# Neighbourhood attention's first head loaded inside the Fourier stage, Fourier products on split operands, second token pass begun in the recurrence

**Trace summary.** One profiled execution on the slowest core, in us unless ns is written; L12 is line 12 of the kernel. 1 busy time (PEld: TensorE's weight loads), 2 busy tenths in 40 slices (PEclk: granted clock), 3 DMA queues, 4 the chain that ended last, 5 costly groups with the idle time before them and its releaser, 6 DMA issues. The chain is left out here.

```text
span 3688.3 us, 39648 instructions
## 1 busy us (share of the span) xinstructions
PE 3255.6 (88%) x14595; PEld 2487.9 (67%) x14595; DVE 1459.1 (40%) x2529; ACT 885.4 (24%) x1437; POOL 797.4 (22%) x841
## 2 busy tenths in 40 slices
PE   4949999899997999966798599799999895999799
PEld 2737888688885666643598488677888533666587
DVE  0023333313312667667654122287100123777533
ACT  1022221211111333332222233332011101444400
POOL 2043222211111212154343422111111001000121
PEclk7679999999997999967899699899999997999899
DMA  5333232412225235033100466422321217666365
GB/s 173 116 130 102 90 103 86 168 57 83 69 80 135 55 76 119 18 99 80 40 11 15 149 187 186 163 94 100 103 79 70 91 44 156 137 153 137 84 194 148
DMA packets 312452, 385.36 MB, mean 104 GB/s; under 512 B 86408, under 2 KB 244217, under 8 KB 297721
## 3 DMA queue, kind: packets, MB, share of 16 engines
q1 hardware_dynamic: 287876, 377.23, 35.6%
q10 hardware_dynamic: 24416, 6.05, 0.9%
HBM read 247.56 MB, written 135.66 MB: 104 GB/s over the span
## 5 line engine op out<-in xcount | busy, mean ns | idle before, releaser
L614 PE MATMUL f_psum_out<-f_x_high,f_w_high 128*128 128x512 f32 x1440 | 566.2, 393 | 29.9 <-DVE f_x_low L597 25.5
L614 PE MATMUL f_psum_out<-f_x_low,f_w_high 128*128 128x512 f32 x1440 | 562.1, 390 | 0.0
L614 PE MATMUL f_psum_out<-f_x_high,f_w_low 128*128 128x512 f32 x1440 | 561.9, 390 | 0.0
L614 PEld LDWEIGHTS f_psum_out<-f_x_high,f_w_high 128*128 128x128 f32 x1440 | 271.5, 189 | 90.2 <-issue 16.4
L614 PEld LDWEIGHTS f_psum_out<-f_x_low,f_w_high 128*128 128x128 f32 x1440 | 271.5, 189 | 57.5 <-issue 1.7
L614 PEld LDWEIGHTS f_psum_out<-f_x_high,f_w_low 128*128 128x128 f32 x1440 | 271.4, 189 | 56.6
L1351 PE MATMUL nbr_psum_o<-nbr_probT,nbr_v 128*128 128x512 f32 (+3 forms) x576 | 236.0, 491 | 0.3 <-ACT nbr_probT L1402 0.3
L484 PE MATMUL p_psum_proj<-p_w_high,p_h_high 128*128 128x512 f32 x512 | 208.0, 406 | 19.7 <-POOL p_w_low L299 11.3
L605 POOL CAST f_w_high<-f_w 128x1024 fp32r<-128x1024 f32 x45 | 46.8, 1040 | 765.8 <-PE f_psum_out L614 549.4
L484 PE MATMUL p_psum_proj<-p_w_low,p_h_high 128*128 128x512 f32 x512 | 202.4, 395 | 0.0
L484 PE MATMUL p_psum_proj<-p_w_high,p_h_low 128*128 128x512 f32 x512 | 202.0, 394 | 0.0
(11 more groups left out here) (544 smaller groups left out, 6218.5 us busy)
## 6 DMA issues: line engine op xcount, KB each, us to landing
f_w<-in_w_fm SPq DMA_DIRECT2D x45, 512.0 KB, 5.7
ada_w<-in_w_ada SPq DMA_DIRECT2D x6, 2048.0 KB, 17.3
scratch_qkmT<-p_qkT_out SPq DMA_DIRECT2D x32, 384.0 KB, 4.7
scratch_z1T<-f_out SPq DMA_DIRECT2D x10, 1024.0 KB, 4.8
p_z<-scratch_z1T SPq DMA_DIRECT2D x16, 640.0 KB, 6.0
p_xt<-in_x SPq DMA_DIRECT2D x16, 512.0 KB, 3.9
p_staging<-in_w_tok SPq DMA_DIRECT2D x8, 1024.0 KB, 5.6
scratch_hT<-p_h_slot SPq DMA_DIRECT2D x16, 512.0 KB, 3.2
```

The source lines that it names most:

```text
L614: last = nc.tensor.matmul(self.p_out[b][:, at], self.w_parts[b][w_part][:, k, :], self.x_parts[x_part][:, k, at], start=(k == 0 and i == 0 ...
```

**Starting point.**

| | before |
|---|---|
| time, median of 3 runs | 3691.78 us (3689.17 to 3693.16) |
| profiled execution, its own time | 3691.31 us |
| its span in the trace | 3688.3 us |
| TensorE busy (PE) | 3255.6 us, 88% of the span |
| VectorE (DVE) busy | 1459.1 us, 40% |
| ScalarE (ACT) busy | 885.4 us, 24% |
| GpSimd (POOL) busy | 797.4 us, 22% |
| mean granted clock of TensorE | 0.92 of full speed |

**Task.**

```python
def hybrid_layer(x, mem, norm_g, w_in, w_out, ...):
    h = rms_norm(x, norm_g)
    proj = h @ w_in
    ...
    branches = [(ya, a_z), (yb, b_z), (yc, c_z), (yd, d_z), (ym, m_z)]
    mixed = jnp.concatenate([y.astype(x.dtype) * jax.nn.silu(z) for y, z in branches], axis=-1)
    return x + mixed @ w_out

def rwkv7_time_mix(r, w_lo, k, v, a_lo, ...):
    ...
    kk = to_heads(k * k_k)
    kk = kk / jnp.maximum(jnp.linalg.norm(kk, axis=-1, keepdims=True), 1e-12)
    ...

def _fourier(u, w_four):
    b, l, _ = u.shape
    ug = u.reshape(b, l, F_GROUPS, F_GROUP_DIM).astype(jnp.float32)
    y = jnp.real(jnp.fft.fft2(ug, axes=(1, 3))) * ((l * F_GROUP_DIM) ** -0.5)
    y = y.reshape(b, l, F_WIDTH).astype(u.dtype)
    return y @ w_four

def _neighbourhood_attention(q, k, v, kc, vc, rel_bias):
    ...
    s_loc = jnp.einsum('brqhd,brkhd->bhrqk', qg, k_rows, preferred_element_type=jnp.float32) * scale
    s_loc = jnp.where(mask[None, None, None], s_loc + bias[None], NEG_INF)
    s_ctx = jnp.einsum('brqhd,bkhd->bhrqk', qg, kc, preferred_element_type=jnp.float32) * scale
    p = jax.nn.softmax(jnp.concatenate([s_loc, s_ctx], axis=-1), axis=-1).astype(v.dtype)
    ...

def second_block(x, c, ctx, ...):
    ...
        f_out = _fourier(fx_in, w_four[l]) * jax.nn.silu(fx_gate)
        na_out = _neighbourhood_attention(qx, kx, vx, kc, vc, rel_bias[l]) * jax.nn.silu(nx_gate)
        x_new = x + g_x * (jnp.concatenate([f_out, na_out], axis=-1) @ w_out[l])
    ...
```

**Change tried.** The Fourier stage splits its operands (folds, channel matrix, kept results, tables) into high and low halves and makes three fp32r products of each; the folds' memory is given to the neighbourhood attention's first head once the folding is over, and that head's keys, queries and bias tables are loaded while the Fourier outputs are computed. The second token pass gets its first tile and its first two weight blocks loaded during the recurrence; the subtraction for its odd weight blocks goes from GpSimd to VectorE, and tile 1 is gated and split behind the fourth weight block. The inverse norm of RWKV's keys is a square root and a reciprocal in place of a power on GpSimd. The host's Fourier tables change only in layout. The diff, cut to its core; lines that are only "..." mark what is left out, and blank lines are dropped:

```diff
     def on_gpsimd(pool):
         yield -3
+        if tables:
+            tables.blank(pool, 1)
         for ap, value in ((raw(ones[:]), 1.0), *fills):
             nc.gpsimd.memset(ap, value)
             pool.drain()
...
         if plan.parts > 1:
             nc.gpsimd.memset(tops[:], -3e38)
         pool.drain().then_inc(ones_ready, 1)
-        if tables:
-            tables.blank(pool)
         if tri:
             for dst, sign in ((tri_q, 1), (tri_k, -1)):
...
         ph.close()
-def tile_pass_2(nc, d, g):
-    ph = Phase(nc, "p2")
+class SecondPass:
+    MB = 5 * GW // P
+    def __init__(self, nc, d):
+        self.d, self.ph, self.early = d, Phase(nc, "p2"), Early(nc, "p2")
+        sb, sem = self.early.sb, self.ph.sem
+        self.staging = [sb(f"staging{b}", [P, DM]) for b in range(2)]
+        self.y, self.yT, self.z = sb("y", [P, 6 * P]), sb("yT", [P, 4, P]), sb("z", [P, 12, P])
+        self.yz_in, self.w_in = sem("yz_in"), [sem(f"w{b}_in") for b in range(2)]
+    def load_yz(self, sp, i):
+        sp.dma_start(self.y[:], tile_of(self.d["y1"], i)).then_inc(self.yz_in, 16)
+        sp.dma_start(self.yT[:], cols_of(self.d["y1T"], i)).then_inc(self.yz_in, 16)
+        sp.dma_start(self.z[:, 0:self.MB], cols_of(self.d["z1T"], i)).then_inc(self.yz_in, 16)
+    def load_w(self, sp, k):
+        sp.dma_start(self.staging[k % 2][:], self.d["w_out1"][k * P:(k + 1) * P, :]).then_inc(self.w_in[k % 2], 16)
...
                     move(i - 1)
             sp.sem_inc(slot_stored, 16)
-            load_yz(0)
-            for k in range(2):
-                load_w(k)
             load_x(0, 0)
             sp.wait_ge(gated[0], 1)
-            load_yz(1)
+            begun.load_yz(sp, 1)
             for k in range(2, MB):
-                sp.wait_ge(w_ready, k - 1)
-                load_w(k)
+                sp.wait_ge(w_ready[k % 2], k // 2)
+                begun.load_w(sp, k)
...
                     pe.wait_ge(x1_ready[1 - b], j + b)
                 for n in range(DM // BANK):
                     for k in range(MB):
-                        pe.wait_ge(w_ready, k + 1)
+                        pe.wait_ge(w_ready[k % 2], k // 2 + 1)
                         for i, (w_part, x_part) in enumerate(PASSES):
                             end = nc.tensor.matmul(p_o[:, n * BANK:(n + 1) * BANK], mix_parts[b][x_part][:, k, :],
                                                    w_parts[w_part][:, k, n * BANK:(n + 1) * BANK],
                                                    start=(k == 0 and i == 0), stop=(k == MB - 1 and i == len(PASSES) - 1))
+                        if first and n == 0 and k == SECOND_AT - 1:
+                            turn_y(0, 1)
                 end.then_inc(o_ready, 1)
                 if not last:
                     turn_y(j + 1, b)
...
                     turn_x(2 * j + b - 1, first=second)
...
                 if not first:
                     fill(i - 1)
-            for b in range(2):
-                high(0, b)
+            high(0, 0)
             for k in range(MB):
+                if k == SECOND_AT:
+                    high(0, 1)
                 act.wait_ge(w_in[k % 2], 16 * (k // 2 + 1))
                 nc.scalar.activation(w_parts[0][:, k], staging[k % 2][:], ACT.Copy).then_inc(w_high_ready, 1)
             tiles(act, tile)
...
                 if not last:
                     low(j + 1, b)
-            for b in range(2):
-                low(0, b)
-            for k in range(MB):
+            low(0, 0)
+            for k in range(0, MB, 2):
+                if k == SECOND_AT:
+                    low(0, 1)
                 pool.wait_ge(w_high_ready, k + 1)
-                nc.gpsimd.tensor_tensor(w_parts[1][:, k], staging[k % 2][:], w_parts[0][:, k], ALU.subtract).then_inc(w_ready, 1)
+                nc.gpsimd.tensor_tensor(w_parts[1][:, k], staging[0][:], w_parts[0][:, k], ALU.subtract).then_inc(w_ready[0], 1)
             tiles(pool, tile)
             for b in range(2):
                 fp.split_weights(nc, pool, 0, b, first=True)
...
                 nc.vector.tensor_scalar(xs[:], x[b][:], x_rstd[:], None, ALU.mult).then_inc(xs_ready, 1)
             gate(0, 0, first=True)
-            gate(0, 1)
+            for k in range(1, MB, 2):
+                if k == SECOND_AT + 1:
+                    gate(0, 1)
+                dve.wait_ge(w_high_ready, k + 1)
+                nc.vector.tensor_tensor(w_parts[1][:, k], staging[1][:], w_parts[0][:, k], ALU.subtract).then_inc(w_ready[1], 1)
             tiles(dve, tile)
             fp.rest_of_input(nc, dve)
...
+    first_head = FirstHead(nc, d)
...
+    fold = [sb(f"fold{b}", [P, 2, 4, FK, P], F32R) for b in range(2)]
...
+    z_parts = [sb(f"z_{part}", [P, 4, NQ_T, D2], F32R) for part in ("high", "low")]
+    cs = [sb(f"cs{b}", [P, 2, NQ_T, P]) for b in range(RAWS)]
...
+    HALVES = NQ_T * 2
+    def table(i, part):
+        return fold[0][:, part, i % 2 * 2:i % 2 * 2 + 2]
...
+                if i >= RAWS:
+                    sp.wait_ge(table_low, i - RAWS + 1)
+                sp.dma_start(cs[i % RAWS][:].rearrange("p s n m -> p (s n m)"), d["dft_tokens"][i]).then_inc(cs_in[i % RAWS], 16)
+            sp.dma_start(turns_raw[:], d["dft_turns"]).then_inc(turns_in, 16)
+            for i in range(RAWS):
+                load(i)
+            sp.wait_ge(fold_low, HALVES)
+            first_head.load(sp)
+            for i in range(RAWS, 2 * RAWS):
+                load(i)
             y2 = d["y2"].rearrange("(r j) c -> j r c", j=PARITIES)
...
+                if i + 2 * RAWS < len(GROUPS_OUT):
+                    load(i + 2 * RAWS)
+                if i == 3:
+                    first_head.load_tables(sp)
+                if i == 2:
+                    sp.wait_ge(row_kept, 1)
+                    sp.dma_start(d["y2"][0:1, :], first_row[:]).then_inc(row_stored, 16)
...
+            for n in range(HALVES):
+                a, odd = n // 2, n % 2
+                at = slice(2 * odd, 2 * odd + 2)
+                pool.wait_ge(fold_high, n + 1)
+                nc.gpsimd.tensor_tensor(fold[a % 2][:, 1, at], full[:, at], fold[a % 2][:, 0, at], ALU.subtract).then_inc(fold_low, 1)
+            for i in range(len(GROUPS_OUT)):
+                if i == 2:
+                    first_head.fill(pool)
+                pool.wait_ge(table_high, i + 1)
+                if i >= 2:
+                    pool.wait_ge(sin_ready, i - 1)
+                nc.gpsimd.tensor_tensor(table(i, 1), cs[i % RAWS][:], table(i, 0), ALU.subtract).then_inc(table_low, 1)
         @block.tensor
         def _(pe):
+            def products(out, pairs, stationary, moving, more=False):
+                for n, (of_stationary, of_moving, k) in enumerate(pairs):
+                    last = nc.tensor.matmul(out, stationary(of_stationary, k), moving(of_moving, k), start=(n == 0),
+                                            stop=(not more and n == len(pairs) - 1))
+                return last
+            over_k = [(s, m, k) for s, m in PASSES for k in range(FK)]
...
             for a in range(NQ_T):
                 for f in range(4):
+                    if a == 0 and f % 2 == 0:
+                        pe.wait_ge(w_low, f // 2 + 1)
                     if f % 2 == 0:
...
+                        pe.wait_ge(fold_low, 2 * a + f // 2 + 1)
                     if a >= 2:
...
+                        pe.wait_ge(z_low, 4 * (a - 2) + f + 1)
+                    products(p_b[a % 2 * 4 + f][:], over_k, lambda part, k: fold[a % 2][:, part, f, k, :],
+                             lambda part, k: w_parts[part][:, f // 2, k, :]).then_inc(z_ready, 1)
...
             for i, (parity, b) in enumerate(GROUPS_OUT):
...
+                pe.wait_ge(table_low, i + 1)
                 if i >= 2:
                     pe.wait_ge(out_ready, i - 1)
+                if i == 0:
+                    pe.wait_ge(z_low, 4 * (NQ_T - 1) + 3)
+                if parity == 1 and b == 0:
+                    pe.wait_ge(z_low, 4 * NQ_T)
+                if i == 1:
+                    pe.wait_ge(row_low, 1)
                 cosines, of_sines = p_b[i % 2], p_b[2 + i % 2]
...
+                last = products(cosines[:], over_k, lambda part, a: table(i, part)[:, 0, a, :],
+                                lambda part, a: z_parts[part][:, parity, a, :], more=parity == 0)
...
+                products(of_sines[:], over_k, lambda part, a: table(i, part)[:, 1, a, :],
+                         lambda part, a: z_parts[part][:, 2 + parity, a, :]).then_inc(sin_ready, 1)
...
+            def high_of_w(i):
+                act.wait_ge(w_ready, i + 1)
+                for k in range(FK):
+                    nc.scalar.activation(w_parts[0][:, i, k, :], p_b[i * FK + k][:], ACT.Copy).then_inc(w_high, 1)
+            def high_of_fold(a, odd):
+                n = 2 * a + odd
+                act.wait_ge(summed, n + 1)
+                if a >= 2:
+                    act.wait_ge(z_ready, 4 * (a - 1))
```

(152 more changed lines are left out.)

231 lines of the change are left out of this document (99 added, 132 removed).

**Predicted.** TensorE was taken to bound most of the kernel; gains of 17 us (second pass), 30 us (Fourier stage) and 26 us (attention start) sum to 73 us, giving 3618 us, range 3600 to 3645.

**Effect.** New time over old: 0.9847, so faster.

| | before | after |
|---|---|---|
| time, median of 4 runs | 3692.47 us (3689.17 to 3693.29) | 3642.05 us (3629.26 to 3649.2) |
| ratio, with its 95% interval | | 0.9847 [0.981, 0.9884] |
| profiled execution, its own time | 3691.31 us | 3649.2 us |
| its span in the trace | 3688.3 us | 3647.2 us |
| mean granted clock of TensorE | 0.92 | 0.918 |

What follows compares the result with a forecast made beforehand.

Steps and rivals of the forecast that it cites:

- Second pass: 17 us forecast: Start of the second token pass: loading tile 0 and two weights during the recurrence was to gain about 17 us.
- the later weights keep their pace: Second token pass: later weights were to keep their pace of two staging buffers, leaving a gain of about 17 us.
- Fourier stage: 30 us forecast: Fourier stage: split products in place of whole fp32 ones, 94 us against 131 us, less 7 us for waits: 30 us gained.
- the 414 that were forecast: Fourier stage: 192 + 12 + 192 + 18 = 414 split products after the change, taking 94 us.
- the first product on the folds keeps its place: Fourier stage: its start was to stay near 2934, the first fold's added splits overlapping work ScalarE and GpSimd did not have.
- the 7 allowed for waits: Fourier stage: 7 of the 37 us allowed for waits on tables, last z halves and behind the first head's loads.
- Eight table waits in series: Fourier stage: each group waits about 8 us for its table, plus 18 us behind first head's loads; 3700 us, slower 0.03.
- Attention start: 26 us forecast: Start of the neighbourhood attention: with queries, keys and tables present, VectorE's first maximum comes earlier, 26 us gained.
- the first maximum comes 8 us after the last Fourier product: Start of the neighbourhood attention: VectorE's first maximum can come about 8 us after the last Fourier product.
- The change of the norm was rightly forecast to move little: End of a stage: the square root in place of the power was to move little; no size given.

**Why the change gained 50 us where 73 were forecast.**

The change made the kernel faster, 3692.5 to 3642.1 us, because TensorE no longer waits for the second token pass's first loads or for the attention's bias tables, and because the Fourier stage's products on whole fp32 operands became cheaper split products. The traces give 61 us for it: 12.8 at the second pass, 22.5 in the Fourier stage, 20.9 at the attention's start, 4.8 in the attention's body. With only the attention's early loads taken back the first maximum came 18.7 us later; with only the pass's early loads taken back its first product came 7.4 us later. No run put the whole-operand products back; their share is read from the two traces. The forecast of 3618 us had the places right and three sizes wrong, and it left out a fourth place, the recurrence.

**Second pass: 17 us forecast, 12.8 measured.** The first product came as much sooner as forecast: 14.5 instead of 31.4 us after the recurrence's last output. The step that failed is "the later weights keep their pace". Weight pairs came 6.7 us apart, as before the change, but the round with tile 1's split behind it took 13.4 us, because ScalarE's order puts that split ahead of the next weights and it waits 7.02 us there until VectorE has gated tile 1, which TensorE transposes only at 2068.20, behind the fourth weight's products. Before the change that work lay ahead of the first product, together with a wait of 8.78 us for tile 1's own loads. Moved behind the fourth weight it made the first tile end 4.1 us later after its first product (44.3 instead of 40.2 us), which gave back 4.1 of the 16.9 us.

Sharing the low halves between two engines brought no faster pace. VectorE's subtraction took 2.12 to 2.22 us where GpSimd's had begun before it, and 1.23 us alone; GpSimd's took 3.32 us where VectorE's was running, and 2.34 us where it began first or was alone. The Trainium skill, page "SBUF — State Buffer", section "Who interferes with whom", says that a VectorE instruction with two SBUF inputs contends with a GpSimd instruction that reads SBUF. This trace agrees: where two overlap, the one that began second is about 1 us longer, and the first keeps its length.

**Fourier stage: 30 us forecast, 22.5 measured.** The price and the count of the products were right: a whole-operand product took 0.91 us (0.86 in the output groups), three split products take 0.68 to 0.70, and the trace has the 414 that were forecast. The Trainium skill, page "FP8 and Floating Point Precision", section "TensorE Precision Notes", says that true FP32 takes four passes through the array; the rows agree roughly, 0.91 us being four times 0.23 and 0.86 a little less. The term that was mis-sized is the rest. That the first product on the folds keeps its place failed: the first split product waited 7.84 us for a fold's low half on GpSimd, where the first whole-operand product had waited 5.79 us for the fold, and it came 16.6 instead of 14.9 us after the stage's first product. Then the products took 106.5 us (2942.94 to 3049.45), not the 94 of the products and the 7 allowed for waits: the last group waited 5.41 us for its table, which SyncE issues behind two stores that held its queue for 4.81 us (the other groups' stores took 1.1 us; with the first head loaded later the wait was still 4.3 us); the eight products after each of the two waits ran at half the clock (granted 0.50, 0.47 us apart at 3041.87); and the output groups' products were 0.233 us apart, where the channel products were 0.227. By an estimate from these rows that is 5.4, 3.4 and 1.3 us, some 10 of the 12.5 us above 94. Eight table waits in series, named as the strongest way to end slower, did not come; there was this one. Moving the table loads ahead of the stores bought only 2.4 us of this, since the stores still held the queue, for 5.46 us, and a wait of 3.2 us for output buffers took the place of the one for the table.

**Attention start: 26 us forecast, 20.9 measured.** The wait of 32.22 us for the bias tables did go. What failed is that the first maximum comes 8 us after the last Fourier product: it came 13.5 us after it. TensorE now waited for GpSimd, which begins its constants only 6 us after the last product and needs 6 us for them. These fills had been hidden behind the table loads.

**Attention body: not forecast, 4.8 us.** Later heads' bias tables are now loaded ahead of the operands of the scores. The waits of VectorE in before, from 3100 to 3480, had six short ones for them, and after has none:

```profile
DVE nbr_psum_m L1429 <- DMA nbr_edge_k<-scratch_rel_tableT: 6.6, 6, 1.7
```

The kernel with the first head loaded late kept this gain, so it is not owed to the early loads; the order of the later heads' loads, which no run put back alone, is what is left.

**The recurrence: nothing forecast, 25.3 us lost in the profiled execution.** TensorE was busy nearly all the time (14.53 to 15.00 of each 15 us from 1815 on), but at half the granted clock until about 65 us into the stage, 10 us in before: the same eight 64x256 products took 2.08 us at half clock and 1.13 at full. No run lays it to a part of the change. With the norm put back to a power the stage took 218.9 us, and with the pass not begun early 232.9; with the later Fourier tables issued ahead of the stores, which touches nothing near it, 218.9; with the first head loaded late, just as far away, 244.2; and with 22 dense products put ahead of it 244.3. Identical code for the recurrence thus took 219 us in one kernel and 244 in another. The times without a trace fit with a clock that changes from execution to execution, also in the kernel before: there the fastest, 3681.4 us, has a mean granted clock of 0.923 and the slowest, 3713.9, one of 0.915; with the dense products it was 0.926 at 3621.6 us and 0.917 at 3661.0. The two traces without the change had the short stage, four of the six of the changed kernel and its variants a longer one; that is too few to say whether the change makes it more frequent. Why the clock comes back early or late stays open. The 22 dense products ended 3.07 us ahead of the stage with the full clock, and the stage still began at half of it; a stretch without any idle time ahead of it was not run.

The Trainium skill, page "TensorE: Matmul & The Clock Gate", section "Seeing it yourself", warns that the trace's clock events have been observed to be unreliable, and that the clock gate has been seen stuck low for over 50 us. Here the records can be believed, since the products themselves slowed with them, from 1.13 to 2.08 us for eight.

Of the 24 us between forecast and median, the three mis-sized terms less the unforeseen 4.8 us are 12. That the median was 3642 and not 3647 us is owed to those 4.8 us, which was luck and not forecast. A longer recurrence in part of the executions could account for the other 12, and so could the stretch ahead of it, which ranged from 1800.1 to 1809.4 us; the executions without a trace do not show where their time went.

The change of the norm was rightly forecast to move little: alone, it came to 1.0016 [0.9993, 1.004] of the kernel before.

**What to carry to other kernels.**

When a long wait at a stage's start is taken away, look for what was done in its shadow, such as fills of constants or a tile's splitting, and price it as the new wait: here it took back 5 to 6 us at the attention's start and 4 us in the weight loop. In a queue that issues in order, put the loads that a later group needs ahead of stores that wait for this group's results, and count the output buffers too, as the next wait there is theirs. A sum of stages should allow some 25 us for a stage whose first products may run at half the clock, and traces are compared stage by stage before a longer stage is laid to the change.

**What was not expected of the hardware.**

A TensorE that was busy for nearly all the time (in the longest case 14.53 to 15.00 of each 15 us from 1815 us on) stayed at half the granted clock for about 10, 40 or 65 us at the start of the same stage of small products (recurrences of 219, 233 and 244 us), the last also 3.07 us after 6.91 us of dense 512-column products that had brought the full clock. SyncE needed 4.81 us to issue one of eight like pairs of stores and about 1.1 us for each of the other seven. This does not look like chance: in all eight traces, before the change and with it, the fourth pair was the long one, 4.57 to 5.46 us, and no other took over 2.33 us; why the fourth, no run shows.
